# The sample part of dilated attention: three 32-column tiles, one load per sequence, late division

### Which function is being tuned?

```
for window, dil in ((128, 1), (512, 4), (2048, 16)):
    idx = n_buf + arange(8)[:, None] - dil * arange(window // dil + 1)   # cached and new keys
    s = q . k[idx] * SCALE                     # per sequence b (8), head h (6), query (8)
    p, lse = masked_softmax(s, idx >= 0);  out_i = p . v[idx]
result = sum_i softmax(lse)_i * out_i
```

### What does the change do?

Weights: `qz` now holds per pair of heads 32 columns, 16 used. The matmuls of pair `pr` write partitions 32*pr to 32*pr + 32, of the scores and of the values, so the three pairs lie in three column groups of the array and p has 96 rows, 48 used. For the values the moving operand is the pair's 128 columns (of each result half is used) and the order is key chunk outside, pair inside. Key c*128 + p is replaced by key 8*p + c: one load per sequence puts 24 KB of consecutive bytes into each partition, and the mask's columns are permuted to match. Three `kv`, two `kT` and four `tp` buffers; the loops are written out; scores(b+1) come before values(b), keys(b+2) behind them; division by the sum happens when the 96x128 result is copied; the result of all sequences is written at the end by six transfers; the new rows of all sequences come in one.

```diff
-    NR, NC, NK, B2 = HA * DEC_S, PAST // P, PAST + DEC_S, 2
-    FILLS = 16
+    NR, NC, NK, NB, NT = 96, PAST // P, PAST + DEC_S, 3, 4
+    KEYS = 6
+    fill_no, taker, n_taken = {}, [], [0, 0]
+    def fill(key, eng): ...                 # numbers the fills of tp, notes who takes them
+    for b in range(-1, DEC_B):
+        if b + 1 < DEC_B:
+            for n in range(KEYS + 1):
+                fill(("k", b + 1, n), 1 if n == KEYS else n % 2)   # 0 ACT, 1 DVE
+        if b >= 0:
+            for n in range(2):
+                fill(("p", b, n), n)
...
+        def take_keys(b, parity, eng, copy, ev):
+            for n in range(KEYS + 1):
+                ...
+                if n in (parity, KEYS) and b >= 2:
+                    eng.wait_ge(scored, b - 1)
+                eng.wait_ge(filled, f + 1)
+                if n < KEYS:
+                    ins = copy(kT[b % 2][:, n // 2, 512 * (n % 2):512 * (n % 2) + 512], tp[f % NT][:, :])
...
             def _(sp):
+                sp.dma_start(q ...), (ident ...), (new[:, :, :] ...)          # const_in, 16 each
+                def load(b):
+                    sp.dma_start(kv[b % NB][:, :, :], t["cache_a"][b, :, :].rearrange("(p c) n -> p c n", p=P)
+                                 ).then_inc(kv_in[b % NB], 16)
+                load(0)
                 sp.dma_start(mask[:, :], t["mask_sa"][:, :]).then_inc(const_in, 16)
+                for b in range(1, NB):
+                    load(b)
+                for b in range(NB, DEC_B):
+                    sp.wait_ge(summed, b - NB + 1)
+                    load(b)
+                sp.wait_ge(done, DEC_B)
+                for h in range(HA):
+                    sp.dma_start(t["cat"][SEQ:N_TOK, ...], o[r:r + DEC_S, ...]).then_inc(o_out, 16)
...
             def _(pe):
-                pe.wait_ge(const_in, 48)
+                pe.wait_ge(const_in, 64)
...
+                def scores(b):
+                    ...
                     for lo, hi in ((0, 512), (512, 1024), (1024, NK)):
                         for pr in range(3):
-                            last = pe.matmul(sc[0:NR, lo:hi], qs[s][:, pr, :], kT[:, pr, lo:hi],
-                                             start=pr == 0, stop=pr == 2)
+                            last = pe.matmul(sc[32 * pr:32 * pr + 32, lo:hi], qz[:, b, pr, :], kT[b % 2][:, pr, lo:hi],
+                                             start=True, stop=True)
+                def transposes(b):
+                    pe.wait_ge(exped, b + 1)
+                    for n in range(2):      # 5 and 4 transposes of p, 96 rows each, in two fills
...
+                def values(b):
+                    for n in range(2):
+                        taken(pe, fill_no["p", b, n])
+                    if b >= 1:
+                        pe.wait_ge(done, b)
                     for c in range(NC + 1):
                         kn = P if c < NC else DEC_S
+                        for pr in range(3):
+                            vs = slice(384 + pr * P, 384 + (pr + 1) * P)
+                            last = pe.matmul(op[32 * pr:32 * pr + 32, 0:P], pT[b % 2][0:kn, c, 32 * pr:32 * pr + 32],
+                                             kv[b % NB][:, c, vs] if c < NC else new[:, b, vs],
                                              start=c == 0, stop=c == NC)
...
+                keys(0)
+                for b in range(DEC_B):
+                    scores(b)
+                    if b >= 1:
+                        values(b - 1)
+                    if b + 1 < DEC_B:
+                        keys(b + 1)
+                    transposes(b)
+                values(DEC_B - 1)
...
             # ACT: take_keys(0), then per b: exps(b), take_keys(b + 1), take_exps(b)
             # DVE: take_keys(0), then per b: softmax(b), out(b - 1), take_keys(b + 1), take_exps(b)
+                def out(b):
+                    dve.wait_ge(exped, b + 1)
+                    dve.reciprocal(st[:, b, 3:4], st[:, b, 2:3]).then_inc(recip, 1)
+                    dve.wait_ge(recip, b + 1)
+                    dve.wait_ge(summed, b + 1)
+                    dve.tensor_scalar(o[:, b, :], op[0:NR, 0:P], st[:, b, 3:4], None, ALU.mult).then_inc(done, 1)
...
-    return {"mask_sa": np.tile(additive(multiplicity(PAST + q - k)), (HA, 1))}
+    k[:PAST] = np.arange(PAST).reshape(P, PAST // P).T.reshape(-1)
+    return {"mask_sa": np.tile(additive(multiplicity(PAST + q - k[None, :])), (12, 1))}
```

More of the change, by code:

```diff
@@ L1238, in take_exps @@
-        def take_exps(i, s, eng, copy, ev):
-            f = 14 + s
-            filled.wait(eng, i, f + 1)
-            summed.wait(eng, i - 1, s + 1)
-            copy(pT[s][:, 0:NC, :], tp[f % 2][:, 0:NC * NR].rearrange("p (c r) -> p c r", r=NR))
-            copy(pT[s][0:DEC_S, NC, :], tp[f % 2][0:DEC_S, NC * NR:(NC + 1) * NR]).then_inc(ev.sem, 1)
+        qz = sb("qz", [P, DEC_B, 3, 32])
+        kv = [sb(f"kv{s}", [P, NC, 768]) for s in range(NB)]
+        new = sb("new", [DEC_S, DEC_B, 768])
@@ L1263, in _ @@
-                for half, count in enumerate((k_in, v_in)):
-                    for s in range(B2):
-                        load(s, s, half, count)
-                with sp.Fori(0, DEC_B // B2) as i:
-                    for s in range(B2):
-                        waits(sp, seen, (filled.sem, filled.at(i, 7 * s + 7)))
-                        load(s, (i * B2 + (B2 + s)) % DEC_B, 0, k_in)
-                    for s in range(B2):
-                        waits(sp, seen, (summed.sem, summed.at(i, s + 1)))
-                        load(s, (i * B2 + (B2 + s)) % DEC_B, 1, v_in)
-                        waits(sp, seen, (done.sem, done.at(i, s + 1)))
-                        sp.dma_start(t["cat"][bass.ds((i * B2 + s) * DEC_S + SEQ, DEC_S), 0:384],
-                                     o[s][:, :]).then_inc(o_out[s].sem, 16)
@@ new lines, in take_exps @@
+                def take_exps(b):
+                    f = fill_no["p", b, 0]
+                    if b >= 2:
+                        act.wait_ge(summed, b - 1)
+                    act.wait_ge(filled, f + 1)
+                    act.activation(pT[b % 2][:, 0:5, :], tp[f % NT][:, 0:5 * NR].rearrange("p (c r) -> p c r", r=NR),
+                                   ACT.Copy).then_inc(ev_a, 1)
+                take_keys(0, 0, act, copy, ev_a)
+                for b in range(DEC_B):
+                    exps(b)
+                    if b + 1 < DEC_B:
+                        take_keys(b + 1, 0, act, copy, ev_a)
+                    take_exps(b)
@@ L1441, in sample_c @@
+                take_keys(0, 1, dve, dve.tensor_copy, ev_d)
+                for b in range(DEC_B):
+                    softmax(b)
+                    if b >= 1:
+                        out(b - 1)
+                    if b + 1 < DEC_B:
+                        take_keys(b + 1, 1, dve, dve.tensor_copy, ev_d)
+                    take_exps(b)
+                out(DEC_B - 1)
 def sample_c(nc, t):
```

237 lines of the change are left out of this document (84 added, 153 removed).

### Where does the old version spend its time?

The page is one execution under the profiler, slowest core; times in us unless marked ns, Lnnn a source line. Parts: engine busy times, 40 slices in busy tenths (PEclk is TensorE's granted clock), DMA queues, the critical chain, the costliest instruction groups (busy, mean ns, idle before and its releaser), DMA issues. The chain is left out here.

```text
span 2521.3 us, 34751 instructions
## 1 busy us (share of the span) xinstructions
PE 2022.9 (80%) x11151; PEld 1291.0 (51%) x11152; DVE 976.8 (39%) x2516; ACT 567.3 (23%) x1292; POOL 108.2 (4%) x173
## 2 busy tenths in 40 slices
PE   7899989688567663777759999999499739899991
PEld 4454555355345452666647778777445314444440
DVE  1221222122178884244425555544233413333334
ACT  1111111121122220222225555544211101111110
POOL 0000000000000000000000000000000030000003
PEclk9999999899776665788867889999799869999996
DMA  7111111435300003322334322322333516775226
GB/s 259 50 42 43 43 50 42 153 127 176 127 11 21 21 22 50 108 89 89 93 100 157 116 98 101 103 99 92 116 102 101 191 34 236 277 275 194 83 83 229
DMA packets 180902, 277.37 MB, mean 110 GB/s; under 512 B 42284, under 2 KB 147532, under 8 KB 180284
## 3 DMA queue, kind: packets, MB, share of 16 engines
q1 hardware_dynamic: 167500, 203.59, 25.4%
q0 software_dynamic: 8704, 55.85, 6.1%
q10 hardware_dynamic: 4608, 16.78, 1.6%
HBM read 226.59 MB, written 78.95 MB: 121 GB/s over the span
## 5 line engine op out<-in xcount | busy, mean ns | idle before, releaser
L218 PE MATMUL p_acc<-p_w,p_hT 128*128 128x384 f32 (+2 forms) x1152 | 420.2, 527 | 27.3 <-DVE p_hT L276 27.3
L218 PEld LDWEIGHTS p_acc<-p_w,p_hT 128*128 128x128 f32 x1152 | 223.0, 194 | 222.9 <-issue 146.7
L2226 PE MATMUL m_hid<-m_w,m_xT 128*128 x512 | 234.6, 612 | 13.5 <-DMA m_w<-in_moe_w 10.7
L1023 PE MATMUL pa_sc<-pa_kT,pa_qT 128*128 128x512 f32 (+4 forms) x528 | 207.0, 500 | 1.1 <-ACT pa_qT L1078 1.1
L1048 PE MATMUL pa_op<-pa_v,pa_pT 128*128 128x64 f32 (+1 forms) x1452 | 201.4, 283 | 0.0
L1162 DVE CUSTOM_DVE_ANT_0 pa_p<-pa_sc,pa_mask 128x256 f32<-128x256 f32 (+7 forms) x192 | 117.4, 612 | 212.7 <-PE pa_sc L1023 138.3
L1048 PEld LDWEIGHTS pa_op<-pa_v,pa_pT 128*128 128x128 f32 (+1 forms) x1452 | 189.5, 202 | 13.5 <-issue 12.2
L2226 PEld LDWEIGHTS m_hid<-m_w,m_xT 128*128 128x128 f32 x512 | 97.1, 195 | 132.2 <-issue 132.2
L1105 ACT ACTIVATE pa_p<-pa_p,pa_nb 128x256 f32<-128x256 f32 (+7 forms) x192 | 126.5, 659 | 71.1 <-DVE pa_nb L1165 70.8
L2170 PE MATMUL m_acc<-m_wo,m_catT 128*128 128x512 f32 (+1 forms) x288 | 133.8, 620 | 9.6 <-DVE m_st L2462 5.8
L2607 DVE COPY m_xT<-m_tp 128x512 f32<-128x512 f32 x32 | 22.1, 692 | 295.1 <-PE m_tp L2218 295.1
(11 more groups left out here) (350 smaller groups left out, 2379.2 us busy)
## 6 DMA issues: line engine op xcount, KB each, us to landing
m_w<-in_moe_w SPq DMA_DIRECT2D x48, 1024.0 KB, 9.9
sa_kv<-in_cache_a SPq DMA_DIRECT2D x20, 1536.0 KB
out_a_s<-in_cache_a POOLq DMA_DIRECT2D x8, 3048.0 KB
sc_x<-in_cache_c SPq DMA_DIRECT2D x136, 128.0 KB
tmp_ys<-m_cat ACTq DMA_DIRECT2D x16, 512.0 KB, 3.0
tmp_ys<-m_x ACTq DMA_DIRECT2D x16, 512.0 KB, 3.9
p_w<-in_w_in SPq DMA_DIRECT2D x4, 1536.0 KB, 11.2
p_w<-in_w_in SPq DMA_DIRECT2D x3, 2048.0 KB, 17.1
```

The source lines that it names most:

```text
L218: last = pe.matmul(acc[c % 4][:, 0:cw], hT[:, k, :], w[:, k, c0:c0 + cw], start=k == 0, stop=k == KD - 1)
L1023: last = pe.matmul(sc[u % 2][:, lo:hi], qT[s][:, j, pr, :], kT[x][:, kp, k0 * C + lo:k0 * C + hi], start=True, stop=True)
L2226: last = pe.matmul(hid[s][:, :], xT[:, k, :], w13[:, bass.ds(e % WB * KD + k, 1), :].rearrange("p o n -> p (o n)"), start=k == 0, stop=k = ...
```

### How long did it take before?

| | us |
|---|---|
| median of three runs | 2527.59 |
| the profiled execution | 2523.37 |
| its span (first to last instruction) | 2521.3 |
| PE busy / DVE / ACT over the span | 2022.9 / 976.8 / 567.3 |
| granted TensorE clock, mean over the span | 0.858 |

### What was predicted before the run?

PE's instruction order was taken to bound the stage. With loads and passes setting the new period, 95.7 us go, less 5 allowed: gain 91, from 2523.4 to 2432.4, or 2436 us against the median; range 2424 to 2478.

### Faster or slower?

New time over old: 0.9633, so faster.

| | before | after |
|---|---|---|
| median, us | 2525.78 (4 runs, 2522.46 to 2527.94) | 2431.67 (4 runs, 2429.93 to 2438.17) |
| ratio, 95% interval | | 0.9633 [0.9611, 0.9655] |
| profiled execution / its span | 2523.37 / 2521.3 | 2432.26 / 2429.8 |

A forecast was written before the change was run, and what follows sets the result against it.

The forecast's parts named there:

- Tiles: Scores and values on PE: three 32-column tiles run in step, factor 3; scores 2.0 us, values 2.3 us per sequence.
- Keys: Key transposes on PE, per sequence: 24 transposes and 3 small ones, 2.9 us.
- transposes of p: PE's transposes of the exponentials: 9 of 96 rows at 0.085 us each, 0.75 us per sequence.
- The pass of 8.2: One sequence on PE, from start of keys to end of values: 8.2 us, against 22.2 before.
- the hole of 3.60 us: PE's gap in the second sequence's keys, both copying engines at the softmax: closes with four banks, 0.3 us of waits left.
- 96 partitions: DVE's softmax: 96 rows take the same 1.23 us as 48, bounds 1.23 and 2.5.
- The load: DMA of one sequence, 3.15 MB: 8.2 us at 383 GB/s plus 1.7 from issue to landing, 9.9 us.
- The period: Ring of three buffers: two periods hold one load (9.9) and one pass (8.2), so 9.05 us per sequence.
- rival C: Clock falls in the stage: half of PE's work at half clock gives 2455 us, everything 2486; chance 0.12.
- The sum: Stage in order: keys(2) at 511, keys(7) at 557.3, next function at 576.2 instead of 671.94, 95.7 us gone.
- The allowance: Taken off the stage's gain: 3 us for a clock not full throughout, 2 us for fetching the written-out loop's instructions.
- The signs: Expected in the trace: next function near 576 to 585 us, scores in threes, kv waits from fourth sequence, DMA share above 0.85.

The follow-up runs named there:

- e9: Changed kernel with four kv buffers, only the values' loops turned (head pair outside, key chunk inside): 2453.77 us, ratio 0.9713.
- e4: Changed kernel with two tp PSUM banks instead of four, still three kv buffers: 2428.31 us, ratio 0.9626.
- e5: Kernel before the change, without the four loads that nobody reads, SP's last loop turn written out: 2518.91 us (one run).
- e1: Changed kernel with the loops of both scores and values turned, head pair outside, key chunk inside: 2464.5 us, ratio 0.9726.
- e7: Changed kernel with four kv buffers, p divided on DVE ahead of its transposes as before the change: 2422.08 us, ratio 0.9599.
- e8: Changed kernel with four kv buffers, only the scores' loops turned (head pair outside, key chunk inside): 2428.46 us, ratio 0.9600.
- e10: Changed kernel with 24 unread identity transposes on PE ahead of keys(3) and keys(5), filling the waits for loads: 2429.73 us, ratio 0.9610.
- e11: Changed kernel with four kv buffers, the mask on its own semaphore, and the first load cut into keys and values: 2420.39 us, ratio 0.9592.
- e3: Changed kernel with the cache laid out as key c*128 + p, loads in 3 KB pieces instead of 24 KB: 2430.6 us, ratio 0.9623.
- e12: Changed kernel with four kv buffers, the mask on its own semaphore, loads 1 to 3 issued only after load 0 landed: 2409.52 us, ratio 0.9527.

### Why was the prediction right?

Step by step, by its own numbers:

- Tiles. Scores 2.0 predicted, 1.96 measured; values 2.3, and 2.2 from their start to that of the keys behind them (508.35 to 510.55); factor 3 was taken from rows with two tiles, and e9 shows it for three. By the 2.38 of the Trainium skill ("TensorE: Matmul & The Clock Gate", Part 3) the prediction had 2.3 and 2.6 us; by its own terms (12 x 0.43 / 2.38 + 0.3, 48 x 0.11 / 2.38 + 0.5) they are 2.5 and 2.7. The trace doesn't bear either out in this shape.
- Keys 2.9, measured 2.84; transposes of p 0.75, measured 0.96 (0.085 each was guessed, it is 0.1); waits 0.3, measured none at four banks once the loop runs (keys(1) still waited 1.56 us for ACT). The pass of 8.2 is 7.95. That the hole of 3.60 us would close was right, and that it needs the four banks (e4).
- 96 partitions cost DVE's softmax 1.23 us, as 48 did; that term held at its lower bound.
- The load. 8.2 us at 383 GB/s plus 1.7: 9.9. Load 7 took 9.9, of which 8.0 are the transfer, 393 GB/s over the whole of it. Once every engine is in full flight it is more, 428 GB/s in the window from 521.91; the Trainium skill ("DMA: Bandwidth & Descriptors", section Bandwidth) has 425 for 16 MB on one core, and this agrees. But loads 3 and 5, on which the period hangs, took 11.2 and 11.7 with the same 8.0 of transfer. So the term that was mis-sized is the part that isn't transfer: 1.7 us, for 3.2 and 3.7.
- The period. Two of them hold one load and one pass. Predicted (9.9 + 8.2) / 2 = 9.05; measured 510.55 to 531.52, 20.97 / 2 = 10.5. Of the 2.9 us over in two periods, 1.5 are the later landing (11.36, from keys(2) to keys(3), for 9.9) and 1.4 the pass of 9.61 us, in which the keys ran at the clock that the wait had lowered. That is a piece of rival C which the prediction had priced for the whole stage and not for the place where the idle time is: it put the wait at 0.9 us each period, but the ring makes it 3.3 to 3.8 in every second one.
- The sum. Keys(2) at 511, measured 510.55, but by errors that cancel: PE started 2.7 us late (492.07 for 489.4, the mask landing late), and the first scores (1.9 us for 3.0), keys(1) with transposes(0) (5.7 for 7) and scores(1) with values(0) (4.0 for 4.3 or more) were shorter than reckoned. From there keys(7) at 557.3, measured 564.04, 6.7 us over; the end from there is 1.0 us shorter (the six output DMAs took 2.07 us to issue instead of 3.0). So the next stage starts at 581.91, where the sum had 576.2 and 5 us of allowance, 581.2. The allowance, 3 us "for a clock not full throughout" and 2 for instructions, went into the period: 4.2 us of slow clock, the rest late landings. There were no holes for fetching instructions on PE (54 packets in the q8 row of the whole kernel for 50), which is where the prediction looked; if the reading of the packets above is right, the fetches are in the landings.
- The signs. The score records, the values and the next stage's start came as named, and the clock was 0.91 from 510 to 565, so rival C did not come true as a whole. Two signs of being right failed: the DMA share is 0.65 over the stage and 0.73 from 510 to 565, not above 0.85, and by the prediction's own sum it could not be, 8 loads of 8.2 us in a stage of 100 us; and PE waits for `kv` at keys(3), (5) and (7), not at each.

The forecast came within 4.3 us of the median, and from profile to profile closer, 2432.4 for 2432.26. The mechanism was right (three tiles in step, and a period made of one load and one pass), two terms were low, the landing and the clock behind the wait, and an allowance of 5 us, set by judgement and not from a row, covered them. That the sum came so close is luck; that it lies in the range is not. Of 89.4 us in the stage, single steps undone give: 5.6 for the four extra loads (e5), 26.5 for the tiles' order (e1), 4.0 for the banks (e4), and 4.1 for the late division (e7, in a ring of four). They need not add up, since in a ring of three a longer pass hides in the waits: e8 and e9, in a ring of four where nothing hides, cost 14.1 and 32.5, 46.6 together against the 26.5. The remainder was not split: it is the half number of records for values (54 for 108), the closed holes and the two sequences overlapping, none of which was undone alone.

### What carries over to other kernels?

Column tiles pay in full only if consecutive matmuls go to different tiles, so the loop over tiles belongs inside the loop over chunks; the same matmuls in the other order gave back 26 of 89 us (values took three times as long, scores not quite twice). In a ring of buffers write down which release issues which load: with three buffers the wait fell on every second sequence, all in one piece, and that piece lowered the clock for the work behind it; a fourth buffer took away both, 13.4 us. And gains upstream of a late load are given back at the next wait (e10, e11), so look for the last wait, not the first. Where a transfer lands late, look at its last packet and at what else that moment's DMA carries, the program's own instructions too.

### What did the runs show of the hardware?

- The clock: it was 0.63 and 0.50 in the keys behind waits of 3.34 and 3.82 us, full behind one of 1.97 and, in e3, one of 2.46; again 0.50 behind 3.33 in e10, and 1.00 where transposes filled the wait. It rose from 0.50 to 1.00 with nothing but transposes on PE (543.35 to 550.04).
- Column tiles: 16 records of 128 columns on one tile of 32 columns took 1.93 us (e9), 48 on three tiles in turn 1.93 us.
- A load of 3 MB landed 9.9 us after its issue (load 7 after, load 1 of e12), 11.2 and 11.7 (loads 3 and 5), or 13.0 (load 0 of e12). Pieces of 3 or 24 KB (e3) and what stands behind it (e12, e1) don't decide. The transfer takes 8.0 us in each of loads 3, 5 and 7; the late part is the last of 16 small packets, in loads 3 and 5 behind a packet of the instruction queue. That the fetch is the cause is not shown, and that of load 0 is open.
- Two loads in pieces of 1.5 KB held up SP's queue: the issue behind them took 4.12 us (e11), where it takes 0.42 behind one in 24 KB pieces.
